# Expert loop of a two-layer mixture-of-experts trunk: row gathers and scatters for all 128 slots, without the branch on the expert's count

**Profiler page.** How to read it: one execution, slowest core, us unless ns; L and a number is a source line. 1 busy time by engine, 2 the same in 40 slices (tenths; PEclk the granted TensorE clock), 3 DMA queues, 4 the chain that set the end, 5 groups by cost and what they waited for, 6 DMA issues and landing times. The chain is left out here.

```text
span 3264.2 us, 42338 instructions
## 1 busy us (share of the span) xinstructions
PE 2915.6 (89%) x13756; PEld 2219.1 (68%) x13756; DVE 2046.0 (63%) x2886; ACT 1563.5 (48%) x2418; POOL 580.2 (18%) x569
## 2 busy tenths in 40 slices
PE   1899998899879999999569999988998899999993
PEld 1577776677667777777356777756776677777772
DVE  3544445555458888888545444464545788888874
ACT  0343333442337777777223424244323677777760
POOL 0100000000043333333110000000003233333320
PEclk9899999899889999999769999999997899999995
DMA  8123433133359999999521243312324799999964
GB/s 204 65 81 113 135 112 107 68 105 129 129 204 356 374 367 368 355 365 362 193 68 61 94 137 121 130 65 83 119 97 192 293 368 356 364 368 363 364 219 180
DMA packets 119523, 671.95 MB, mean 206 GB/s; under 512 B 27404, under 2 KB 28684, under 8 KB 84396
## 3 DMA queue, kind: packets, MB, share of 16 engines
q1 hardware_dynamic: 86764, 608.19, 50.8%
q0 software_dynamic: 31456, 57.70, 5.4%
q10 hardware_dynamic: 1152, 4.19, 0.3%
HBM read 655.20 MB, written 56.98 MB: 218 GB/s over the span
## 5 line engine op out<-in xcount | busy, mean ns | idle before, releaser
L1818 DVE TENSOR_TENSOR ew_lo<-ew,e_hi 128x2048 fp32r<-128x2048 f32 x260 | 595.8, 2292 | 191.1 <-ACT e_hi L1676 191.0
L671 PE MATMUL bank<-h_hi,w_hi 128*128 128x512 f32 x1248 | 515.8, 413 | 40.8 <-DVE gt L754 15.3
L1676 ACT ACTIVATE e_hi<-ew 128x2048 fp32r<-128x2048 f32 x260 | 497.5, 1914 | 103.7 <-PE bank L1963 79.8
L605 DVE TENSOR_TENSOR w_lo<-raw,w_hi 128x1024 fp32r<-128x1024 f32 x198 | 242.6, 1225 | 426.2 <-ACT w_hi L597 426.0
L671 PE MATMUL bank<-h_hi,w_lo 128*128 128x512 f32 x1248 | 503.9, 404 | 0.0
L671 PE MATMUL bank<-h_lo,w_hi 128*128 128x512 f32 x1248 | 501.8, 402 | 0.0
L1963 PE MATMUL bank<-e_hi,x_hi 128*128 128x512 f32 x1040 | 419.6, 403 | 0.0
L1963 PE MATMUL bank<-ew_lo,x_hi 128*128 128x512 f32 x1040 | 408.5, 393 | 0.0
L1963 PE MATMUL bank<-e_hi,x_lo 128*128 128x512 f32 x1040 | 406.4, 391 | 0.0
L1578 POOL DMA_INDIRECT y_d<-y,idx x128 | 218.2, 1705 | 624.3 <-issue 527.1
L597 ACT ACTIVATE w_hi<-raw 128x1024 fp32r<-128x1024 f32 x198 | 208.2, 1052 | 250.5 <-DMA raw<-in_wmix 170.7
(11 more groups left out here) (282 smaller groups left out, 4430.1 us busy)
## 6 DMA issues: line engine op xcount, KB each, us to landing
ew<-in_wexp SPq DMA_DIRECT2D x130, 2048.0 KB, 9.9
raw<-in_wmix SPq DMA_DIRECT2D x294, 512.0 KB, 4.0
ew<-in_wexp SPq DMA_DIRECT2D x130, 1024.0 KB, 9.8
yt<-y_d SPq DMA_DIRECT2D x8, 3072.0 KB, 10.1
ada<-in_ada SPq DMA_DIRECT2D x4, 2048.0 KB, 18.2
h_d<-htok ACTq DMA_DIRECT2D x8, 512.0 KB, 2.9
v_d<-vB SPq DMA_DIRECT2D x1, 3840.0 KB
xg<-h_d,idx POOLq DMA_INDIRECT x130, 9.3
```

What stands on the lines that cost most here:

```text
L605: nc.vector.tensor_tensor(w_lo[q % SPLIT][:], raw[u % RAW][:], w_hi[q % SPLIT][:].bitcast(F32), ALU.subtract).then_inc(lo_done, 1)
L671: ins = nc.tensor.matmul(out, lhs, rhs, start=start, stop=stop)
L1676: nc.scalar.activation(e_hi[h][:], up_part(ew, j, h), ACT.Copy).then_inc(whi_done, 1)
L1818: nc.vector.tensor_tensor(up_part(ew_lo, j, h), up_part(ew, j, h), e_hi[h][:].bitcast(F32), ALU.subtract).then_inc(wlo_done, 1)
```

**Starting point.**

| | before |
|---|---|
| median of 3 runs | 3265.4 us (3262.01 to 3269.83) |
| profiled execution | 3265.95 us, span 3264.2 us, granted clock 0.941 |
| TensorE matmuls busy | 2915.6 us (89%) |
| VectorE busy | 2046.0 us (63%) |
| ScalarE busy | 1563.5 us (48%) |
| GpSimd busy | 580.2 us (18%), 569 instructions |
| L1544 gather, x128 | 190.0 us busy, 1484 ns each |
| L1578 scatter, x128 | 218.2 us busy, 1705 ns each |
| DMA | 671.95 MB in 119523 packets, mean 206 GB/s |
| queue q0 (the indirect DMAs) | 31456 packets, 57.70 MB, 5.4% of 16 engines |

**Task.**

```
scores = jax.nn.sigmoid(h2 @ router_w)                 # 512 x 64
_, idx = lax.top_k(scores + router_bias, TOP_K)        # TOP_K = 6
gsel = take_along_axis(scores, idx, axis=1)
gsel = gsel / sum(gsel) * ROUTED_SCALE
order = jnp.argsort(idx.reshape(-1))                   # rows sorted by expert
counts = zeros(64).at[flat_e].add(1)                   # 3072 rows / 64 experts: 48 on average
padded = (counts + 127) // 128 * 128                   # blocks of 128 rows per expert
xb = h_pad[row_t].reshape(n_blocks, 128, 1024)         # gather
yb = lax.map(expert_block, (xb, blk_e))                # swiglu: 1024 -> 2 x 256 -> 1024
yb = yb * row_g[:, None]
return zeros.at[row_t].add(yb)                         # back to the tokens
```

**Modification.** The helper that loads the count and branches is removed, and gather and scatter always issue their request for 128 slots. Buffers, waits and the order of the work stay as they are.

```diff
@@ gather
-                        by_count(e, rows)
+                        rows(BLK)
@@ helper
-                    def by_count(e, rows):
-
-                        if isinstance(e, int) and e < 8:
-                            rows(BLK)
-                            return
-                        n = pool.value_load(cntrow[0:1, bass.ds(e, 1)], min_val=0, max_val=S)
-                        with pool.If(n > BLK // 2):
-                            rows(BLK)
-                        with pool.Else():
-                            rows(BLK // 2)
-
```

**After the run.** The edit cost 0.61% of the run time.

The kernel after takes 3284.66 us, the median of 5 runs (3280.41 to 3286.87), against 3265.4 us for the one before. The ratio is 1.0061, 95% interval 1.0049 to 1.0073. The profiled execution has a span of 3284.5 us at a granted clock of 0.942, against 3264.2 us at 0.941.

What follows compares the result with a forecast made beforehand. The prediction took TensorE to bound the expert loop, with DMA engines nearly as full at 0.99; GpSimd's saving and the transfers summed to 0 on its path, so 3265 us, range 3258 to 3273, chance within 0.2% 0.80.

Steps and rivals of the forecast that it cites:

- TensorE sets the pace at 9.68 us per expert: Expert loop: TensorE is busy all the time at full granted clock, 31 experts passing in 300 us, 9.68 us each.
- GpSimd's work falls and is off the path: Gathers and scatters from the ninth expert: about 1 us or more saved per request, hidden by 3.5 to 4.3 us idle.
- The sum on TensorE's path is 0: Expert loops: GpSimd's saving and the added transfers change TensorE's time by 0; last two scatters may give 1 us per layer.
- how long the y buffers (19 us) and the weight buffers (over two periods) could wait: Expert loop: two y buffers leave about 19 us for 9.0 us scatters, four weight buffers over two periods for 9.1 us loads.
- Full scatters were expected to land in 9.0 us: Expert loop: scatters of 128 slots land in 9.0 us in place of 6.2.
- The price of skipped slots as DMA time, 0.8% more: Expert loop: small packets at about 0.01 us each add about 38 engine-us per 300 us, 0.8% of DMA engines' time.
- The slower side that was named, full DMA engines at 3274 us: Expert loops: if DMA engines are the real limit, 0.8% of some 1,100 us adds 9 us, 3274 us; chance slower 0.12.

**Why the prediction was wrong.**

The prediction was 3265 us with a chance of 0.80 for no change. The kernel became slower, by 0.61%, to 3284.66 us. The main cause: with lists of 128 slots the gathers of token rows land 13.9 us after their issue in place of 9.1, a little more than the 13.6 us that they have before TensorE is ready to turn their rows (read in a kernel with the same issues and no such wait), so TensorE waits in many steps of the expert loops. With each gather issued one expert earlier and nothing else changed, gathers still took 14.2 us to land in the first loop, and the ratio fell from 1.0061 to 1.0018. What is left of the loss lies in the second loop, where the transfers then fell behind step by step.

- **TensorE sets the pace at 9.68 us per expert: right for the kernel before, and the reason why small waits count.** Nothing hides a wait of TensorE there. Between the first and the last transposes of gathered rows the two loops took 614.2 and 615.9 us, then 622.9 and 626.8.
- **GpSimd's work falls and is off the path: right.** A scatter took 1.02 us to issue in place of 1.71. With the branch kept and 128 slots in both arms the ratio was 1.0056 (1.0039 to 1.0072): the branch is worth nothing either way, the lists are all of it. The requests go out earlier without the branch, which widened the gather's time from 11.7 to about 13.6 us; that didn't help, since the gather follows the scatter in the same queue. Counted from the issue of the scatter ahead of it, the gather's rows were there after 3.7 + 9.1 = 12.8 us before (wanted after 15.4), and after 2.8 + 13.9 = 16.7 us now (taken after 16.7).
- **"The sum on TensorE's path is 0": wrong, and this step failed.** The two loops took 19.6 us more. The prediction worked out how long the y buffers (19 us) and the weight buffers (over two periods) could wait, but not the gather: that was the transfer with the least room, 9.1 us of 11.7. Even before the change, 10 of 96 experts in the middle of the loops had their rows read within 0.5 us of the landing. The two rows that give 11.7 us, the issue of a gather and the second transposes after it, stood in the trace of before.
- **The size of the delay was taken from the wrong place.** Full scatters were expected to land in 9.0 us, read at the start of the loop, where only some of the requests were full lists. In the middle of the loop, with every list full, they took 11.0 us, and the gathers 13.9. In that same stretch at the start the gathers of before took 10.8 us, with 11.7 to go by.
- **The price of skipped slots as DMA time, 0.8% more: about right, and no guide to the loss.** The share of q0, the queue of the gathers and scatters, went from 11.4 to 12.0%; the sum had taken all 62 requests for short lists (3,968 packets more), and there were 2,855 more. The time per small packet comes out at about 0.01 us again. The share of all queues fell from 0.97 to 0.94.
- **The slower side that was named, full DMA engines at 3274 us: the direction was right, the mechanism was not the main one.** With the earlier gathers the DMA engines served full lists and weights with TensorE never idle in the first loop, at 365 GB/s, and that loop lost nothing. In the second they did not quite keep pace: gathers took 13.3 us to land early in it and 22.1 near its end, and 4 us were lost. In the changed kernel, whose TensorE waits, this does not show: gathers land in 13.9 us in the middle of the first loop and in 14.1 us in the middle of the second.
- **What makes a full list slow is waiting behind the weights.** With the same lists and bytes, but weights in packets of 4 KB in place of 16 and 8, gathers landed in 7.3 us and scatters in 7.5. Each skipped slot is still a packet of its own in the queue: 10,944 packets more, 171 times 64. The Trainium skill, page "DMA: Bandwidth & Descriptors", section "Queues, rings and completion order", states that each DMA engine goes round the queues that have work, a whole packet at a time, where a packet is a group of some 9 to 17 descriptors; the trace agrees in that the landing fell from 13.9 to 7.3 us with shorter weight packets, though it doesn't show the turns themselves, nor how a packet of the profile compares with that group. So it is shown that the packets of the weights set the landing, and that writing the longer list isn't what takes the time, since the lists were the same; the turns are likely and not shown. The kernel with 4 KB packets was nearly as slow (1.0052), but by another way: the weights' queue fell behind during each loop, and 9 of the 12.5 us lost in the loops are the wait for the last block of each, whose index list took 14.1 and 15.1 us in that queue, was 3.7 and 3.4. With lists by the count the same packets cost nothing (1.0002).
- **Scatters have a part of their own.** With full lists for the gathers alone the ratio was 1.0024 (1.0012 to 1.0036). With earlier gathers and full scatters, ScalarE waited 42.8 us for the y buffers in the second loop; with earlier gathers and the scatters by the count the ratio was 0.9996 (0.9986 to 1.0007), the loss gone. In the changed kernel itself that wait does not appear, so there the full scatters can only act through the transfers that share the DMA engines with them, the gathers behind them above all. How the 20 us divide between the two lists was not measured by itself.

**What to carry to other kernels.**

For every transfer of a pipelined loop, write down the time from its issue to its reader beside the time to its landing, before calling it off the path; the one with the least room decides, and here it was not the largest. A slot that an indirect DMA skips moves no row but takes its place in the queue, so a padded list is not free beside a full stream of large packets. If the padding is wanted for simpler code, issue the gather one step earlier, and look at the buffer behind the scatter too. Then compare landings at the start and at the end of the loop, not only in its middle: if they are steady, the request is only late and an earlier issue cures it; if they grow, as in the second loop here, the transfers can't keep the pace, and an earlier issue only puts it off.

**What the runs showed of the hardware that was not expected.**

- The landing of an indirect request depends on the packets of the other queue: a full gather took 13.9 us beside weights of 16 and 8 KB per packet and 7.3 us beside 4 KB. With lists by the count the same cut took gathers only from 9.1 to 8.0 us, and scatters from 6.2 to 6.8. The records show hardly any more DMA time for it (12.0 against 11.3% for q0), so the share of busy time didn't warn of it. The kernel before with 4 KB packets had the DMA engines busy 1.00 of the time and lost nothing; the changed kernel had 0.94 in the middle of the loop and lost 20 us.
- The page's tally of HBM counts skipped slots as if they were rows of 4 KB. It rose by 22.29 MB read and 22.55 MB written, together 44.8 MB, and 171 requests of 64 slots of 4 KB are 44.8 MB; q0's own bytes rose by 0.05 MB. With full lists for the gathers alone only the read side rose, to the same 677.49 MB. Whether anything is moved in HBM for them is open.
- GpSimd's instruction for a scatter of 128 slots took 1.02 us in straight code, while the one behind the branch is put at 1.71 on average, and at 1.59 with 128 slots in both arms. With the branch left at the scatters alone, the gathers, now in straight code, are put at 2.44 us (median). So this duration does not tell the length of the list; what sets it is open.
